# Gathering the last four expert tiles of a PEER layer as halves, in another order

## The diff under test

The last four tiles (60 to 63) instead of the last one are gathered as halves. Their four down halves go out first, in the order of the tiles, each as soon as its slot is free. The four up halves follow. Each up half has a semaphore of its own, which the sum waits for. The indices of the halves (twice the expert's number, plus 0 or 1) are made for four ranks in the two operations that made them for one. GpSimd waits for them before tile 60 instead of before tile 63. In the last four sums the warming products stand behind the wait for the diagonal, and there are 3, 1, 1 and 1 of them; before there were 3, 3, 3 and 1, ahead of that wait.

```diff
+LAST = 4
-        last_idx = sb(ctx, "last_idx", [P, 2], U32)
+        last_idx = sb(ctx, "last_idx", [P, 2, LAST], U32)
...
-        last_idx_ready, last_up_in = sem("last_idx_ready"), sem("last_up_in")
+        last_idx_ready = sem("last_idx_ready")
+        last_up_in = [sem(f"last_up_in{i}") for i in range(LAST)]
...
             def up(n):
-                if n >= TILES - SLOTS:
-                    keep_warm(pb[2], 3 if n < TILES - 1 else 1)
+                if TILES - SLOTS <= n < TILES - LAST:
+                    keep_warm(pb[2], 3)
                 if n == 0:
                     begin_sum(acc_banks, hs)
                 pe.wait_ge(adiag_ready, n + 1)
-                if n == TILES - 1:
-                    pe.wait_ge(last_up_in, 16)
+                if n >= TILES - LAST:
+                    keep_warm(pb[2], 3 if n == TILES - LAST else 1)
+                    pe.wait_ge(last_up_in[n - TILES + LAST], 16)
...
-                        ins = v.tensor_scalar(last_idx[:, i:i + 1], eidx[:, HPAIRS - 1, TOPK - 1:TOPK], 2.0, float(i),
+                        ins = v.tensor_scalar(last_idx[:, i, :], eidx[:, HPAIRS - 1, TOPK - LAST:TOPK], 2.0, float(i),
                                               ALU.mult, ALU.add)
...
+            halves = experts.rearrange("n (a d) -> (n a) d", a=2)
             for n in range(TILES):
...
                 if n >= SLOTS:
                     pool.wait_ge(up_done, n - SLOTS + 1)
-                if n < TILES - 1:
+                if n == TILES - LAST:
+                    pool.wait_ge(last_idx_ready, 1)
+                if n < TILES - LAST:
                     nc.gpsimd.indirect_dma_start(
                         tile[n % SLOTS][:].rearrange("p a d -> p (a d)"), None, experts,
                         bass.IndirectOffsetOnAxis(eidx[:, n // TOPK, n % TOPK:n % TOPK + 1], 0)).then_inc(
                             tile_in[n % SLOTS], 16)
-
-            halves = experts.rearrange("n (a d) -> (n a) d", a=2)
-            pool.wait_ge(last_idx_ready, 1)
-            for i, arrived in enumerate((tile_in[SLOTS - 1], last_up_in)):
-                nc.gpsimd.indirect_dma_start(tile[SLOTS - 1][:, i, :], None, halves,
-                                             bass.IndirectOffsetOnAxis(last_idx[:, i:i + 1], 0)).then_inc(arrived, 16)
+                else:
+                    late = n - TILES + LAST
+                    nc.gpsimd.indirect_dma_start(
+                        tile[n % SLOTS][:, 0, :], None, halves,
+                        bass.IndirectOffsetOnAxis(last_idx[:, 0, late:late + 1], 0)).then_inc(tile_in[n % SLOTS], 16)
+
+            for late in range(LAST):
+                nc.gpsimd.indirect_dma_start(
+                    tile[SLOTS - LAST + late][:, 1, :], None, halves,
+                    bass.IndirectOffsetOnAxis(last_idx[:, 1, late:late + 1], 0)).then_inc(last_up_in[late], 16)
```

## What the kernel has to compute

```python
def expert_block(args):
    xb, ib, gb = args
    u = w_down[ib]
    a = jnp.einsum('tkd,td->tk', u, xb).astype(jnp.float32)
    a = jax.nn.gelu(a, approximate=False) * gb
    vsel = w_up[ib]
    return jnp.einsum('tk,tkd->td', a.astype(vsel.dtype), vsel)
...
h = _layer_norm(DEEPNORM_ALPHA * h + ffn, ln2_g[l], ln2_b[l])
```

## Baseline

| | |
|---|---|
| median of 3 runs | 333.09 us (332.87 to 346.35) |
| profiled execution, its own time | 334.12 us |
| its span, slowest core (core 7) | 332.3 us |
| spans of the 8 cores | 327.0 to 332.3 us |
| PE / DVE / ACT / POOL busy | 73% / 62% / 27% / 22% |
| DMA: moved, mean rate | 101.33 MB, 305 GB/s |
| gathers' queue (software) | 67.11 MB, 59.7% of 16 engines' span |
| chain that ended last, share of tile gathers | 39% |

### Its profile

One profiled execution on the slowest core, in us unless ns is written; L12 is line 12 of the kernel. 1 busy time (PEld: TensorE's weight loads), 2 busy tenths in 40 slices (PEclk: granted clock), 3 DMA queues, 4 the chain that ended last, 5 costly groups with the idle time before them and its releaser, 6 DMA issues.

```text
span 332.3 us, 4920 instructions; the slowest of 8 cores (327.0 to 332.3 us)
## 1 busy us (share of the span) xinstructions
PE 242.2 (73%) x1918; PEld 164.2 (49%) x1918; DVE 205.9 (62%) x538; ACT 91.2 (27%) x194; POOL 73.2 (22%) x73
## 2 busy tenths in 40 slices
PE   7799999999999985717566375576535555568973
PEld 5587699778997644403355133343212222224541
DVE  1642599789302593899785877545659745545545
ACT  3634598656311232420031100032000040000002
POOL 1000000000000044134316242452433335333000
PEclk9799999999999996987979856979755678656997
DMA  7999996959999949999999999999999999999970
GB/s 194 324 317 327 304 320 216 260 203 306 255 367 343 312 132 294 305 351 336 336 343 340 344 339 343 351 322 336 325 327 340 344 343 338 334 339 344 331 276 32
DMA packets 16071, 101.33 MB, mean 305 GB/s; under 512 B 2092, under 2 KB 2604, under 8 KB 5680
## 3 DMA queue, kind: packets, MB, share of 16 engines
q0 software_dynamic: 9360, 67.11, 59.7%
q1 hardware_dynamic: 6688, 33.91, 32.0%
HBM read 100.75 MB, written 0.26 MB: 304 GB/s over the span
## 4 chain that ended last, share of the span: by engine, by line
DMA 42%; PE 42%; issue 6%; DVE 4%; ACT 2%; POOL 1%; SPq 1%; DVEq 0%; POOLq 0%
DMA tile<-in_experts,eidx 39%; PE wide L448 8%; PE wide L676 7%; PE proj L448 6%; DMA raw_even<-in_w_xm 3%; PE wide L472 3%; PE proj L472 2%; PE small L742 2%; PE small L494 2%; PE proj L742 2%; POOL tile L1478 1%; PE small L484 1%; PE small L648 1%; PE wide L716 1%; PE small L576 1%
## 5 line engine op out<-in xcount | busy, mean ns | idle before, releaser
L676 PE MATMUL wide<-tile,adiag 128*64 128x256 f32 x512 | 92.1, 509 | 74.2 <-DVE adiag L1434 74.2
L1426 DVE CUSTOM_DVE_ANT_0 xd<-tile,h 128x1024 f32<-128x1024 f32 x64 | 78.4, 1225 | 47.4 <-DMA tile<-in_experts,eidx 43.5
L676 PEld LDWEIGHTS wide<-tile,adiag 128*64 128x64 f32 x512 | 41.8, 176 | 121.6 <-DVE adiag L1434 100.7
L1478 POOL DMA_INDIRECT tile<-in_experts,eidx x63 | 70.0, 1112 | 131.0 <-PE wide L676 106.5
L1055 ACT ACTIVATE gel<-dots 128x1 f32<-128x1 f32 x64 | 12.6, 202 | 133.2 <-DVE dots L1426 133.0
L1434 DVE TENSOR_SCALAR adiag<-cst,gel,gate 128x64 f32<-128x64 f32 x64 | 22.3, 350 | 14.8 <-ACT gel L1055 14.4
L1467 POOL COPY h1T<-gb 128x16 f32<-128x16 f32 x1 | 0.2, 196 | 98.3 <-PE small L648 98.3
L1117 DVE TENSOR_TENSOR lo_even<-raw_even,hi_even 128x1024 fp32r<-128x1024 f32 x8 | 9.6, 1220 | 12.7 <-ACT hi_even L876 12.7
L725 PE MATMUL proj<-wmq,cst 128*128 128x256 f32 x44 | 12.4, 418 | 0.0
L876 ACT ACTIVATE hi_even<-raw_even 128x1024 fp32r<-128x1024 f32 x8 | 8.2, 1052 | 13.0 <-DMA raw_even<-in_w_in 13.0
L1097 DVE TENSOR_TENSOR x_lo<-x_raw,x_hi 128x1024 fp32r<-128x1024 f32 (+1 forms) x5 | 5.1, 1012 | 9.0 <-ACT x_hi L863 8.9
(11 more groups left out here) (295 smaller groups left out, 460.5 us busy)
## 6 DMA issues: line engine op xcount, KB each, us to landing
raw_odd<-in_w_in SPq DMA_DIRECT2D x2, 1024.0 KB, 16.1
raw_even<-in_w_in SPq DMA_DIRECT2D x2, 1024.0 KB, 9.5
w_om<-in_w_in SPq DMA_DIRECT2D x2, 1024.0 KB, 13.6
raw_odd<-in_x_rows SPq DMA_DIRECT2D x2, 1024.0 KB, 8.8
raw_even<-in_w_in SPq DMA_DIRECT2D x4, 512.0 KB, 6.3
wo_a<-in_w_out SPq DMA_DIRECT2D x1, 2048.0 KB, 12.2
wo_m<-in_w_out SPq DMA_DIRECT2D x2, 1024.0 KB, 9.4
wq_first<-in_w_query SPq DMA_DIRECT2D x2, 1024.0 KB, 12.2
```

The costliest lines, as they stand in the source:

```text
L676: ins = mm(bank[i * T:(i + 1) * T, 0:2 * P], stationary, w_rows[:, first:first + 2 * P], start=False, stop=last)
L1426: v.tensor_tensor_reduce(out=xd[:], in0=tile[n % SLOTS][:, 0, :], in1=h1[:], scale=1.0, scalar=0.0, op0=ALU.mult, op1=ALU.add, accum_out=d ...
L1478: nc.gpsimd.indirect_dma_start(tile[n % SLOTS][:].rearrange("p a d -> p (a d)"), None, experts, bass.IndirectOffsetOnAxis(eidx[:, n // TOP ...
```

## Measured

Slower: a run takes 1.2% more time than it did.

The changed kernel takes 338.39 us (median of 10) against 332.91 us (median of 10) for the kernel before. The ratio is 1.0119, with a 95% interval of 1.0084 to 1.0153: slower by about 4 us, inside the 2% band and clear of noise. Four of the ten changed runs and one of the ten before, at 346 to 353 us, had a lower clock on one half of the chip; they stand in the two medians, which therefore lie further apart than the kernels, but the ratios here leave such runs out, and in the last experiment that left only two. The profiled execution took 335.68 us, with a span of 333.9 us on its slowest core (core 0); before it was 332.3 us (core 7).

The account below looks back on a forecast made before the run. The gathers were taken to bound the last thirty microseconds. With the last sum waiting for its gather alone, 333.09 - 1.05 = 332.0 us, put at 332.1 for smaller packets; range 331.2 to 334.2 us.

Parts of the forecast that it names:

- PE keeps up at full clock: Sums 60 to 62: 1.08 us and one warming product (0.35 us) each fit inside the 1.65 us of a half.
- The clock as the strongest way to the other side: Between sums 59 and 60 TensorE's clock may fall to 0.50; four sums take 2.5 us each, about 335.5 us; full fall 20%.
- The same bytes: Gathers of the last tiles: same bytes and arithmetic, only another half arrives last; last landing stays at about 324.4.
- smaller packets: In the gathers: a little left for them, from 332.0 to the forecast 332.1 us.
- The gain itself: Behind the last gather: the last sum waits for its gather alone, 324.4 instead of 325.45, 1.05 us less.

Follow-up runs that it names:

- the last experiment: The kernel before, the changed kernel (1.0113) and the changed kernel with 8 warming products instead of 3 ahead of sum 60 (334.52 and 336.78 us), on one chip.

## Looking back

### Why the prediction was wrong

The prediction forecast a small gain, 332.1 us or 1 us less than before. Measured was a loss of 1.2%, about 4 us. Its sum rested on the step "PE keeps up at full clock", and this is the step that failed: TensorE had neither the full clock nor, with the products between its last sums, the pace.

**Main cause: TensorE's clock fell in the idle time that the change makes.** For each tile TensorE does one sum, which adds the tile's up half to the output. With all four down halves of the last tiles, 60 to 63, gathered first, it has no sum to do between tile 59 and the first up half. On the slowest core it stood idle from 316.30 to 319.17 us, the granted clock fell from 1.00 to 0.50 late in that time, and the next two sums took 1.98 us each instead of 1.08, each followed by a warming product (a product whose result nobody uses, to keep the clock up) of 1.22 us instead of 0.70. From the start of the first of the four sums to the end of the last it took 8.9 us, and the last started 3.9 us after its data had landed. When only the idle time was filled, with 8 warming products instead of 3, the clock stayed at 1.00 on seven of eight cores and the ratio to the kernel before was 1.0046 (1.0013 to 1.0079), on another chip than the 1.0119 of the change. With both kernels traced on one chip, the time from the last landing to the end of the last sum, a mean over eight cores, was 1.9 us before, 3.7 us changed and 2.2 us with the gap filled, and the mean span 329.35, 332.60 and 330.54 us. The filled gap is worth 1.5 us in the mean there, and 2.9 us would be won on the slowest core of the first trace (8.9 us for the four sums, where 6.0 are needed at full clock). The low clock costs this much only together with the three warming products between the last sums: with these products alone left out, and the clock still fallen on all eight cores, the time from the last landing to the end of the last sum was 1.9 us and the ratio 1.0035 (1.0003 to 1.0068). The Trainium skill says in "TensorE: Matmul & The Clock Gate", section "HAM oscillation — how this bites in real kernels", that a wait for a transfer between two bursts of matmuls can put TensorE back to its low clock, so that the next burst starts slow; the trace agrees, with the sum of 1.98 us after 2.87 us of waiting.

Point by point:

- *The clock as the strongest way to the other side.* The mechanism was named, with the right place and the right sum of 1.97 us, and a time of 335.5 us. What failed is its chance: 20% for a full fall, with nothing for it in the sum. In the first trace it happened in part or in whole on all eight cores, and in the second trace of the changed kernel too. The three warming products ahead of sum 60 stand at the start of the gap, not in it, and fill 1.56 us of the 5.1 between the end of sum 59 (314.06) and the start of sum 60 (319.17). The price of one sum was low too: with its warming product it took 3.05 us at the low clock (319.17 to 322.22), where 2.5 had been forecast. That the forecast total for this case, 335.5 us, lies near the measured time (336.9 by the ratio) is partly luck: it had four sums at the low clock and no later landing, and in the trace of the slowest core it was two sums, each dearer.
- *"PE keeps up at full clock": mis-sized even at full clock.* A sum of 1.08 us and a warming product of 0.35 made 1.43 us, which was to fit into the 1.65 us between two halves. The 0.35 us are a misreading: a product is two records, which take 0.70 us together in the trace before, and 0.63 us from start to start. The traces show 1.64 us from one sum to the next (318.98, 320.63, 322.28, 323.92), and the up halves come faster than forecast, 1.35 us apart on the slowest core (four of them from 319.12 to 323.16). The fourth sum starts 4.9 us after the first (318.98 to 323.92), so on that core it would start 0.9 us after its data at best. With the gap filled, leaving out the three products took the time from the last landing to the end of the last sum from 2.1 to 1.6 us and the ratio from 1.0046 to 1.0018, though the intervals of the two overlap.
- *"The same bytes": right, but not the same time.* The last 4.19 MB, the size of four tiles, took 13.8 us in both traces of the kernel before, and 14.4 to 15.3 us in all seven traces with eight halves, 14.4, 14.6 and 14.7 beside 13.8 on the same two chips; the 4.19 MB ahead of them took 12.6 to 12.8 us in every trace. On one chip the last landing came 13.4 us after the start of DVE's dot of tile 59, the last one gathered whole, instead of 12.4. That the eight halves, downs first, cost 0.6 us or more over four tiles is shown; whether by the size of a row (4 KB instead of 8), by the number of packets (144 for each further gather) or by the order is not. On one more chip, without a trace of the kernel before, the halves took 14.4 us with each up half behind its down half, and 14.7 to 15.3 with the downs first. The prediction had left 0.1 us for smaller packets.
- *The gain itself: right in mechanism, but never seen in the time.* The dots, DVE's products with the down halves, no longer stand at the end: the dot of tile 63 starts at 318.10 on the slowest core after the change, at 323.59 before, and the sums wait for nothing of DVE any more. The 1.05 us (0.9 in the mean of the eight cores: 1.97 us from the last landing to the end of the last sum, less a sum of 1.08) were lost again, and more: 1.5 us or more to the clock, 1.0 us to the later landing, and some 0.5 us to the warming products between the last sums at full clock.
- *Halving alone costs nothing in total.* With each up half right behind its down half, and the warming products as before, the kernel took the time of the kernel before (1.0001, 0.9967 to 1.0034), though its last half landed no sooner than in the changed kernel (13.1 us after the dot of tile 59, each on its chip). It is the order, all downs first, that makes the idle time.

The terms add up. On the chip where both kernels were traced side by side, the mean span grew by 3.25 us: 1.00 us of longer wait from the dot of tile 59 to the last landing, 1.74 us from there to the end of the last sum, and 0.52 us that lie ahead of tile 59. In the first pair of traces it grew by 2.47 us: 0.98, 2.11 and -0.62. What lies ahead of tile 59 has another sign in each pair, so it is no effect of the change that is shown.

### What to carry to other kernels

When transfers are reordered so that one engine's inputs all come last, look at what TensorE does in the meantime: idle time off the path to the end still costs if the clock falls and the work behind it is that path. In this kernel warming products helped where they filled the gap up to the next real work, and behind it each one stood in the way, at the low clock above all. Take the pace of a group of products from start to start, not from the sum of busy times.

### What the runs showed of the hardware

- The granted clock fell in a gap of 2.87 us on core 0, between 318 and 319 us. From the end of sum 59 at 314.06 TensorE had done only the three warming products (1.56 us).
- It didn't come back with the work: on core 0 TensorE was busy without a break from 319.17 on, and the clock stood at 0.50 until about 325.5 us.
- The fall isn't the same from core to core. In the same execution core 5 did sum 60 in 1.08 us and sum 61 in 1.98, core 7 sum 60 in 1.97 and sum 61 in 1.26. With 8 warming products the clock still fell on one core of eight in each of the two traces, after 3.43 us of idle time on the one and 2.55 us on the other; another core kept 1.00 after the same 2.55 us. With 8 products there and none between the last sums it fell on four cores of eight, during the later sums.
- Eight gathers of 4 KB rows moved the last 4.19 MB more slowly than three of 8 KB rows and two of 4 KB did, by 0.6 us or more of 14, on the two chips that have traces of both.
